# Split units and fused norm sums in a four-layer hybrid decoder trunk

## The diff under test

The units of the stages are split into their matmul part and the part of VectorE or ScalarE behind it, which may come one unit later (`out_add`, `down_add`, `u_mul`, `gate_mul`, `z_copy`, `mix_copy`, `v_stats`, `v_norm`, `v_mixed`, `final_copy`). `both` puts `norm_a` into the step of the stage that makes its x. The pipelines get 7 stages in place of 9 (layer 0), 6 in place of 8 (layer 2), 11 in place of 12 (layers 1 and 3), and 2 in place of 3 at the end. pool_scale is applied where VectorE copies the mixed rows out of PSUM, and no longer to the group weights. The sample's 16 rows are handled for all eight channel chunks in one instruction. The final rows are scaled for a whole block, into the space of hT, before they are transposed; three staging buffers in place of two take them out, and ScalarE copies all but the last. Some weight loads are asked for earlier: `early` is now drained whenever a slot comes free.

```diff
     def free(tile):
         plan.put(tile)
+        if early:
+            load(early.pop(0))
 
     early = [("grp", 0, 0)] + [("ada", 0, t) for t in range(8, 12)] + [("out", 0, t) for t in range(4)]
-    early += [("ada", 0, t) for t in range(12, 24)]
+    early += [("ada", 0, t) for t in range(12, 20)] + [("gate", 0, 0), ("up", 0, 0)]
+    early += [("ada", 0, t) for t in range(20, 24)]
...
             if step in ada_steps:
-                parts.append((ada_part(i, 4), 4, 0.5, 1.0))
+                parts.append((ada_part(i, 4), 4, 0.1, 1.0))
             weave(parts)
...
     def norm_a(key):
-        return lambda b: [(squares(key)(b), 8, 0.0, 0.85), (sums(key)(b), 8, 0.12, 0.95)]
+
+        return lambda b: [(squares(key)(b), 8, 0.25, 0.93), (sums(key)(b), 8, 0.33, 1.0)]
+
+    def both(*stages):
+
+        return lambda b: [part for stage in stages for part in stage(b)]
...
-        return lambda b: [(root(b), 1, 0.0, 0.02), (scaled(b), 8, 0.03, 0.85), (shifted(b), 8, 0.12, 0.95)]
+        return lambda b: [(root(b), 1, 0.0, 0.02), (scaled(b), 8, 0.08, 0.85), (shifted(b), 8, 0.17, 0.95)]
...
-            for oc in range(8):
-                p.outproj(i, b, oc)
-                if b == order[-1] and oc % 2:
-                    free(("out", i, oc // 2))
-                yield
-        return each(8)(units)
+            for oc in range(9):
+                if oc < 8:
+                    p.outproj(i, b, oc)
+                    if b == order[-1] and oc % 2:
+                        free(("out", i, oc // 2))
+                if oc:
+                    p.out_add(i, b, oc - 1)
+                yield
+        return each(9, 0.0, 0.95)(units)
...
     def pool(i):
-        late = []
-
         def units(b):
             if b == order[0]:
                 load(("grp", i, 0))
-                p.pool_weights(i)
+                p.pool_hist(i)
+                yield
                 plan.sample_row(i)
+                p.pool_row(i)
+                yield
                 p.pool_sample(i)
+                yield
+                p.sample_copy(i)
                 yield
             for tt in cfg.tiles(b):
                 plan.z(i, tt)
                 p.pool_z(i, tt)
-                if late:
-                    p.pool_mix(i, late.pop())
-                late.append(tt)
-                yield
-            p.pool_mix(i, late.pop())
+                yield
+                p.z_copy(i, tt)
+                yield
+                p.pool_mix(i, tt)
+                yield
+                p.mix_copy(i, tt)
+                yield
             if b == order[-1]:
                 plan.last_rows(i)
                 p.pool_last(i)
                 free(("grp", i, 0))
-            yield
-        return each(lambda b: tiles(b) + 1)(units)
+                yield
+        return each(lambda b: 4 * tiles(b) + (b == order[-1]))(units)
...
+            for tt in cfg.parts(b) + [None] * (b == order[-1]):
+                tb = late.pop() if late else None
+                if tb is not None:
+                    p.v_stats(i, tb)
+                yield
+                if tb is not None:
+                    p.v_norm(i, tb)
+                yield
+                if tt is not None:
+                    if tt == "s":
+                        plan.v_sample(i)
+                    else:
+                        plan.v(i, tt)
+                    p.v_rows(i, tt)
+                    late.append(tt)
+                else:
+                    for t in range(4):
+                        free(("v", i, t))
+                yield
+                if tb is not None:
+                    p.v_mix(i, tb)
+                yield
+                if tb is not None:
+                    p.v_mixed(i, tb)
+                yield
+                if tb == "s":
+                    p.v_last(i)
+        return each(lambda b: 5 * (tiles(b) + (b == order[-1])))(units)
...
     def final(b):
-        for tt in cfg.parts(b):
-            plan.final(tt)
-        p.final(b)
-        yield
+        def root():
+            p.norm_rstd("fin", b)
+            yield
+
+        def scaled():
+            for c in range(8):
+                p.final_scale(b, c)
+                yield
+
+        def turned():
+            for tt in cfg.parts(b):
+                plan.final(tt)
+                p.final_turn(tt)
+                yield
+                p.final_copy(tt)
+                yield
+        return [(root(), 1, 0.0, 0.02), (scaled(), 8, 0.08, 0.55), (turned(), 2 * tiles(b), 0.55, 1.0)]
...
-    before = each(tiles)(fetch)
+    before = each(tiles, 0.0, 0.24)(fetch)
     for i in range(cfg.DEPTH):
-        n1 = [norm_a((i, 0)), norm_b(i, 0)]
-        n2 = [norm_a((i, 1)), norm_b(i, 1), gates(i)]
+        n1 = [both(before, norm_a((i, 0))), norm_b(i, 0)]
+        n2 = [both(outproj(i), norm_a((i, 1))), norm_b(i, 1), gates(i)]
         if i == 0:
             plan.pool(i)
             p.pool_prep(i)
-            pipeline([before] + n1 + [pool(i), later, outproj(i)] + n2, i, (4, 5, 6, 7))
+            pipeline(n1 + [pool(i), later] + n2, i, (3, 4, 5, 6))
         elif i % 2 == 0:
             plan.pool(i)
             p.pool_prep(i)
-            pipeline([before] + n1 + [pool(i), outproj(i)] + n2)
+            load(("grp", i, 0))
+            for t in range(4):
+                load(("out", i, t))
+            early.extend([("gate", i, 0), ("up", i, 0)])
+            pipeline(n1 + [pool(i)] + n2)
         else:
             plan.gmlp(i)
             p.gmlp_prep(i)
-            pipeline([before] + n1 + [v_rows(i), later, u(i), later, later, outproj(i)] + n2)
+            for t in range(4):
+                load(("v", i, t))
+            load(("u", i, 0))
+            early.extend([("u", i, t) for t in range(1, 4)] + [("out", i, t) for t in range(4)])
+            early.extend([("gate", i, 0), ("up", i, 0)])
+            pipeline(n1 + [v_rows(i), later, later, u(i), later] + n2[:2] + [later, n2[2]])
         ada_need(i, 5)
         if i == 0:
             p.history()
         before = ffn(i)
-    pipeline([before, norm_a("fin"), each(1)(final)])
+    pipeline([both(before, norm_a("fin")), final])
...
+        def sample_norm(i, wh, b, r):
+            for past in x_written(x_of_norm((i, wh)), 7, b):
+                w.wait_ge(*past)
+            dve.tensor_tensor(out=t16[:, :, :], in0=xT[:, :, 0:NS],
+                              in1=rstd[:, r, 0:NS].unsqueeze(1).broadcast_to([128, 8, NS]),
+                              op=ALU.mult).then_inc(*sg.t_new.up(i, wh, "s1"))
+            w.wait_ge(*sg.t_new.at(i, wh, "s1"))
+            dve.tensor_tensor(out=t16[:, :, :], in0=t16[:, :, :], in1=Amod[:, i % 2, wh, :, 1:17],
+                              op=ALU.mult).then_inc(*sg.t_new.up(i, wh, "s2"))
+            w.wait_ge(*sg.t_new.at(i, wh, "s2"))
+            w.wait_ge(*sg.mod_new.at(i, 3 * wh))
+            if i or wh:
+                w.wait_ge(*sg.h_new.at(*((i, 0) if wh else (i - 1, 1)), "s"))
+            if wh and i % 2 == 0:
+                w.wait_ge(*sg.acc.at("ns", i))
+            dve.tensor_tensor(out=hs32[:, :, :], in0=t16[:, :, :], in1=mod[:, i % 2, 24 * wh:24 * wh + 8, 1:17],
+                              op=ALU.add).then_inc(*sg.hs_new.up(i, wh))
...
-        def pool_weights(i):
-            w.wait_ge(*sg.slot_in[plan.slot[("grp", i, 0)]].at(("grp", i, 0)))
-            w.wait_ge(*sg.scale_in.at(i))
-            gv = wgroups(("grp", i, 0))
-            for k in range(2):
-                dve.tensor_tensor(out=gv[:, :, k, :], in0=gv[:, :, k, :], in1=R1.rearrange("p (g n) -> p g n", g=4),
-                                  op=ALU.mult).then_inc(*sg.grp_scaled.up(i, k))
...
+        def mix_copy(i, tt):
             for quad in range(2):
                 p = banks.place.get(("mix", i, tt, quad), 0)
                 w.wait_ge(*sg.acc.at("mix", i, tt, quad))
-                dve.tensor_copy(out=wk[:, 4 * quad:4 * quad + 4, cfg.cols(tt)],
-                                in_=ps[:, p, :].rearrange("p (c n) -> p c n", c=4)).then_inc(
-                    *sg.wk_new.up("mix", i, tt, quad))
+                dve.tensor_tensor(out=wk[:, 4 * quad:4 * quad + 4, cfg.cols(tt)],
+                                  in0=ps[:, p, :].rearrange("p (c n) -> p c n", c=4),
+                                  in1=cvcols("pool_scale", (i // 2) * 8 + 4 * quad, 4, 128),
+                                  op=ALU.mult).then_inc(*sg.wk_new.up("mix", i, tt, quad))
...
+        def final_scale(b, c):
             r = rstd_ring.place.get(("fin", b), 0)
-            for tt in cfg.parts(b):
-                npart = NS if tt == "s" else 128
-                here = cfg.cols(tt)
-                for c in range(8):
-                    read = (sg.y_read, (tt, c)) if c < 7 else (sg.acc, ("y", tt))
-                    q = tmp_slot(("y", tt, c), read)
-                    w.wait_ge(*sg.rstd_new.at("fin", b, 1))
-                    for past in x_written(x_of_norm("fin"), c, b):
```

(112 more changed lines are left out.)

262 lines of the change are left out of this document (114 added, 148 removed).

## The computation

```python
for i in range(DEPTH):                      # D = 1024, FF = 2816, DEPTH = 4
    sh1, sc1, g1, sh2, sc2, g2 = split(silu(c) @ w_ada[i] + b_ada[i], 6)
    h = rmsnorm(x, norm_mix[i]) * (1 + sc1) + sh1
    if i % 2 == 0:                          # pooling mixer, windows 2, 4, 8, 16
        pooled = windowed_mean(h_ext) - h
        out = (einsum('btgc,gcd->btgd', pooled, w_grp) * scale) @ pool_w_out
    else:                                   # gMLP, chunks of 128 rows
        u, v = split(h @ w_in, 2)
        v = layernorm(v, ln_g, ln_b)
        out = (u * (tril(w_s) @ v + b_s)) @ w_out
    x = x + g1 * out
    h = rmsnorm(x, norm_ffn[i]) * (1 + sc2) + sh2
    x = x + g2 * ((silu(h @ w_gate) * (h @ w_up)) @ w_down)
return rmsnorm(x, norm_final)
```

## The kernel as it stood

| | before |
| --- | --- |
| the profiled execution's time | 2903.2 us |
| its span (core 4, the slowest) | 2901.7 us |
| spans of the eight cores | 2865.5 to 2901.7 us |
| TensorE matmuls busy | 2625.1 us (90%), 16791 instructions |
| VectorE busy | 1230.5 us (42%), 2728 instructions |
| ScalarE busy | 778.7 us (27%), 1484 instructions |
| granted TensorE clock, mean | 0.957 on core 4 |
| median of three timed runs | 3199.46 us (2893.35 to 3240.6) |

### Profiler output for the unedited kernel

The page is one execution under the profiler, slowest core; times in us unless marked ns, Lnnn a source line. Parts: engine busy times, 40 slices in busy tenths (PEclk is TensorE's granted clock), DMA queues, the critical chain, the costliest instruction groups (busy, mean ns, idle before and its releaser), DMA issues.

```text
span 2901.7 us, 47367 instructions; the slowest of 8 cores (2865.5 to 2901.7 us)
## 1 busy us (share of the span) xinstructions
PE 2625.1 (90%) x16791; PEld 1545.2 (53%) x16975; DVE 1230.5 (42%) x2728; ACT 778.7 (27%) x1484; POOL 212.0 (7%) x273
## 2 busy tenths in 40 slices
PE   3486999999789899999989899999879989999996
PEld 2353555555456455555555455555456545555543
DVE  1573242333566523223378323242556642423246
ACT  2455101112441620110156410101343261010122
POOL 2010101000000000010100010101000000000000
PEclk9698999999899999999999999999989999999996
DMA  9584426444013333452602443526201432222202
GB/s 178 97 119 68 73 44 85 69 64 61 2 23 60 50 59 59 66 81 44 87 3 31 73 75 50 85 32 95 31 8 16 59 42 32 33 41 30 37 24 95
DMA packets 188477, 165.53 MB, mean 57 GB/s; under 512 B 5267, under 2 KB 149067, under 8 KB 188218
## 3 DMA queue, kind: packets, MB, share of 16 engines
q0 software_dynamic: 165200, 137.77, 33.3%
q1 hardware_dynamic: 23050, 24.72, 3.0%
HBM read 291.39 MB, written 10.67 MB: 104 GB/s over the span
## 4 chain that ended last, share of the span: by engine, by line
PE 81%; issue 5%; DVE 5%; ACT 4%; SPq 3%; DMA 1%; DVEq 0%; ACTq 0%; another core or an unknown queue 0%; POOLq 0%
PE ps L1049 21%; PE ps L1055 21%; PE ps L1067 20%; PE ps L1039 6%; PE ps L993 5%; PE ps L1027 3%; SPq L1566 3%; PE ps L894 2%; PE ps L1080 1%; DVE tmp L1296 1%; PE ps L865 1%; DVE xT L1311 1%; DMA wsl<-ffn_w_up 1%; PE ps L944 1%; ACT sq L1120 1%
## 5 line engine op out<-in xcount | busy, mean ns | idle before, releaser
L1055 PE MATMUL ps<-hT,wsl 128*128 128x512 bf16 (+3 forms) x3515 | 694.6, 341 | 16.2 <-DMA wsl<-ffn_w_up 16.1
L1049 PE MATMUL ps<-hT,wsl 128*128 128x512 bf16 (+3 forms) x3434 | 683.6, 341 | 24.9 <-ACT hT L1147 19.2
L1465 DVE TENSOR_TENSOR wk<-ps,sq 128x512 bf16<-128x512 f32 (+3 forms) x440 | 258.8, 588 | 1021.6 <-PE ps L1055 972.5
L1067 PE MATMUL ps<-wk,wsl 128*128 128x512 bf16 (+3 forms) x3484 | 646.5, 342 | 5.8 <-ACT rstd L1132 2.5
L1198 ACT ACTIVATE sq<-ps 128x512 bf16<-128x512 f32 (+3 forms) x440 | 226.1, 514 | 1411.3 <-PE ps L1049 1411.2
L1311 DVE SCALAR_TENSOR_TENSOR xT<-ps,mod,xT 128x512 f32<-128x512 f32 (+2 forms) x640 | 410.0, 642 | 309.6 <-PE ps L1067 249.1
L1049 PEld LDWEIGHTS ps<-hT,wsl 128*128 128x128 bf16 x3520 | 344.7, 99 | 299.1 <-issue 34.4
L1055 PEld LDWEIGHTS ps<-hT,wsl 128*128 128x128 bf16 x3520 | 347.7, 99 | 291.8 <-issue 23.3
L1067 PEld LDWEIGHTS ps<-wk,wsl 128*128 128x128 bf16 x3520 | 347.4, 99 | 281.3 <-issue 19.4
L1039 PE MATMUL ps<-wk,wsl 128*128 128x512 bf16 (+3 forms) x1262 | 248.4, 341 | 2.0 <-issue 0.2
L1120 ACT ACTIVATE sq<-xT 128x512 bf16<-128x512 f32 (+3 forms) x360 | 188.7, 536 | 170.6 <-PE ps L894 103.3
(11 more groups left out here) (99 smaller groups left out, 1184.2 us busy)
## 6 DMA issues: line engine op xcount, KB each, us to landing
wsl<-w_ada POOLq DMA_DIRECT2D x96, 512.0 KB, 12.5
wsl<-ffn_w_gate POOLq DMA_DIRECT2D x44, 512.0 KB, 8.0
wsl<-ffn_w_up POOLq DMA_DIRECT2D x44, 512.0 KB, 9.7
wsl<-ffn_w_down POOLq DMA_DIRECT2D x44, 512.0 KB, 8.8
xT<-xp SPq DMA_DIRECT2D x16, 512.0 KB, 17.0
wsl<-gmlp_w_in POOLq DMA_DIRECT2D x16, 512.0 KB, 11.3
yp<-arena SPq DMA_DIRECT2D x16, 512.0 KB, 2.6
wsl<-pool_w_out POOLq DMA_DIRECT2D x8, 512.0 KB, 12.8
```

Source lines behind the costliest of these rows:

```text
L1049: ins = pe.matmul(ps[:, pg, 0:n], wcols(("gate", i, t))[:, k, fc * 128:(fc + 1) * 128], hT[:, k, span(b)], start=k == 0, stop=k == 7)
L1055: ins = pe.matmul(ps[:, pu, 0:n], wcols(("up", i, t))[:, k, fc * 128:(fc + 1) * 128], hT[:, k, span(b)], start=k == 0, stop=k == 7)
L1067: ins = pe.matmul(ps[:, p, 0:n], wrows(tile)[:, kk % 2, oc * 128:(oc + 1) * 128], wk[:, kk, span(b)], start=kk == 0, stop=kk == nk - 1)
L1465: dve.tensor_tensor(out=wk[:, wc, span(b)], in0=ps[:, banks.place.get(("up", i, t, fc, b), 0), 0:n], in1=sq[:, sq_ring.place.get(("silu", ...
```

## On the chip

Slower: a run takes 0.85% more time than it did.

The changed kernel took 2924.5 us (median of five runs, 2924.1 to 2927.9); beside the kernel before, the ratio is 1.0085, with a 95% interval of 1.0059 to 1.011: 0.85% slower.

The account below looks back on a forecast made before the run. TensorE was taken to bound the kernel, its waits being what can be won: 48 + 33 + 8 + 15 = 104 us, from 2903.2 to 2799 us, and 14 us of clock made 2785 us, range 2715 to 2850 us.

Parts of the forecast that it names:

- The fused step's price: Half layers' pipelines: one add and square, 1.18 us, left for each of 45 block steps; 48 of 101 us go.
- Fewer steps: Filling and draining a pipeline takes fewer steps in which ScalarE and VectorE set the pace; no separate size.
- competition for x at the start: Earlier weight requests compete with x, so only half of the 16.1 us wait for ffn_w_up was counted, 8 us.
- The start: Layer 0: pool_scale applied at the evacuation removes the pooled-sample wait, 33 us; the ffn_w_up wait gives 8 us.
- The end: A block of scaled rows ahead of the final transposes saves 15 of the last stage's 18.5 us wait.
- The clock: Granted clock falls where TensorE waits, first and last slices above all; fewer gaps may return some 14 us.
- The strongest way to the other side: Fused chain stalls TensorE: half of 360 sums wait 1.18 us, 212 us; kernel 2958 us; slower by over 2%, 0.06.

## Review

### Why the prediction was wrong

A time of 2785 us was forecast, 4% down; it was 2924.5 us, 0.85% up. The main cause of the measured outcome: in layers 1 to 3 the squares and sums of a norm were put into the step of the projection that makes their x, and that makes these three pipelines 49 us longer, while weights asked for in the wrong order cost another 34 us; together they outweigh the 51.5 us that the change wins at the start (20.7) and the end (30.8). The changed kernel with the down projection's weights asked for first and the norms put back into steps of their own took 0.980 of the time before, with 880.0 us in the three pipelines; with the norms fused these took 929.2 us, and with the late weights too, as the change has it, 963.1 us. The kernel before has 890.6 us there, so the rest of the change, the split units among it, is worth some 11 us in these pipelines, hardly more than cores of one execution differ by (880.7 to 891.1 us in the kernel before). These are figures of each execution's slowest core. On the mean of the eight cores the norms cost 45 us and the weights 32, the start wins 10 and the end 31, and the rest of the change 8: the order of the causes is the same.

- **The fused step's price was the step that failed.** The prediction left TensorE to wait for one residual add and one square, 1.18 us, per block, 53 us in place of 101. It was 112.1 us. The two operations took their 641 and 544 ns; what was missed is that the square does not follow its add. In the trace of the changed kernel a square stood in ScalarE's queue behind work of the layer norm that waited for VectorE, which waited for TensorE: it started 10.5 us after its x was ready, and TensorE stood 3.2 us. In a step of its own the norm finds x finished a step ago: with the norms put back the waits on squares fell from 112.0 to 38.3 us, below what was forecast for the fused form. But the 49 us are not that wait alone: 53.8 of these 73.7 us came back as waits on the layer norm's output, the idle time of the three pipelines fell by 25.1 us, and the other 24.1 us are the same matmuls at a higher granted clock. The 49 us are measured; that the queue is what unfused steps escape is read from one stretch of one trace. In layer 2, which has no layer norm, the pipeline got 15.5 us shorter as well, with 6.7 us less of waits on squares; what else the fused step costs there is not shown.
- **Fewer steps did not pay.** Taking one or two steps out of each pipeline was named as a gain at its half-filled ends, though the sum has no term for it. With the norms in steps of their own again every pipeline has two steps more than with fused norms, and is 15 to 18 us shorter. Fusing in the kernel before, with the change's order of stages, made the three 86 us longer and the kernel 3.2% slower.
- **The load order was not in the sum.** The prediction read the earlier requests as competition for x at the start; it did not ask whose place they take in the queue. In layer 1 the tiles of the last down projection left at 676.8 us for a pipeline that began at 676.0 us, where they had been 28 us ahead. TensorE waited 34.2 us for them in the three pipelines; putting them first shortened these by 33.9 us, and putting the mixer's tiles first in the kernel before lengthened them by 37.7 us.
- **The start gave half at most.** The waits for the pooled sample (32.9 us) and for ffn_w_up (16.1 us) went, and x came sooner: its first transposes began at 14.9 us in place of 24.6. But the constant columns came no sooner. Their transposes began at 59.5 us, against 52.7, behind a new wait of 34.1 us, and 12.0 us on w_ada were added. The waits for x and for the columns were 37.4 us together before and 43.5 after, so one had only taken the other's place. 41 us were counted (33 for the sample, 8 for ffn_w_up), 20.7 came on the slowest cores, and 9.9 on the mean of the eight (283.1 to 273.2 us). Why the columns were late was not tried.
- **The end gave more than was counted.** The wait fell by the 15.0 us forecast, and the stretch by 30.8, with a mean granted clock of 0.93 in place of 0.74 in it; its transposes were busy 22.2 us in place of 44.2.
- **The clock went the other way.** The prediction hoped for 14 us from fewer gaps. In the three pipelines the mean granted clock fell from 0.95, 0.93 and 0.94 to 0.91, 0.92 and 0.90, and the same matmuls were busy some 20 us longer.
- **The strongest way to the other side was named rightly.** A stall of the fused chain was priced at 212 us of waits; the fused norms in the kernel before came to 172.8 us, in the changed kernel they came to 112.1. The split v units are part of the difference: with the old ones in the changed kernel, the down weights asked for first, it was 134.5. The time of 2924.5 us lies between the 2785 us forecast and the 2958 us of this rival, which got too small a chance.

### What to carry to other kernels

A pipeline step with few stages is not a short one: where stages fed each other through three engines inside one step, the three pipelines were 49 us longer for all that they had fewer steps, so try a consumer a step behind its producer first and count the steps at the ends afterwards. One wait that shrinks is not yet time won: see what the idle time and the clock of the stretch did. A prefetch is a place in a queue and a claim on buffers: ask for tiles in the order in which they are first read, and check it in the queue's timeline at each border of stages. When a change bundles a gain at the ends with a new order in the middle, table the stretches before summing the waits.

### What the runs showed of the hardware

TensorE's clock fell behind the late loads, and that cost little beside the waits themselves. At the first of them, in the changed kernel (view by windows: stretch, length; busy us of TensorE's matmuls, its weight loads, VectorE, ScalarE and GpSimd; granted clock, DMA share, GB/s):

```profile
676.00:681.20 5.20, 3.11 (x53) 2.51 (x50) 3.72 (x17) 0.00 (x0) 2.94 (x4) 1.00 0.57 57
681.20:698.30 17.10, 7.12 (x21) 2.84 (x22) 3.01 (x13) 1.07 (x2) 0.00 (x0) 0.50 0.66 107
698.30:720.00 21.70, 17.70 (x88) 8.28 (x86) 14.39 (x34) 12.91 (x23) 0.00 (x0) 1.00 0.00 1
```

For 17.1 us the granted clock was 0.50, the 1.2 GHz level, in which TensorE was busy 7.1 us, with 21 matmuls; then it was back at 2.4 GHz. It fell while TensorE stood waiting for the first tile (7.3 us), and rose during an unbroken run of 20 matmuls. In the same first 27 us of this pipeline the kernel before had a clock of 1.00 throughout. The Trainium skill, in TensorE: Matmul & The Clock Gate, under "What's actually happening", has the throttled state as the default that activity releases; the trace agrees, as far as this stretch of 17.1 us goes. With the down projection's weights asked for first these waits were gone, 34.2 us in the three pipelines, and the pipelines were 33.9 us shorter: 29.7 us of idle time, and only 4.2 us of matmuls.

Removing these waits did not bring the clock back in layers 1 and 3 (0.91 with those weights first, 0.91 and 0.90 as the change has it). With the norms unfused as well it was 0.94 there, and the matmuls of the three pipelines were busy 24.1 us less. So in these two layers the lower clock went with the fused steps; which of their waits lowered it is not shown.
